# Storing queries and keys transposed as two 64-row halves: splitting before the transposes, not after them

**Trace summary.** The page is one execution under the profiler, slowest core; times in us unless marked ns, Lnnn a source line. Parts: engine busy times, 40 slices in busy tenths (PEclk is TensorE's granted clock), DMA queues, the critical chain, the costliest instruction groups (busy, mean ns, idle before and its releaser), DMA issues. The chain is left out here.

```text
span 3210.4 us, 48830 instructions
## 1 busy us (share of the span) xinstructions
PE 3085.3 (96%) x18258; PEld 2652.5 (83%) x18258; DVE 1902.7 (59%) x3388; ACT 1694.0 (53%) x3148; POOL 1107.0 (34%) x642
## 2 busy tenths in 40 slices
PE   6999999999689998999999999999999999999999
PEld 5887887877589988888888988888898888888998
DVE  2565746457356656666666777777766666653333
ACT  3443443443367764655555666666656555543443
POOL 0331414115236653222323222222223322334665
PEclk9999999999779999999999999999999999998999
DMA  4664736434535553223234322222252333334343
GB/s 147 185 177 131 205 122 177 142 124 131 162 114 180 165 184 121 76 95 103 89 103 136 110 77 90 90 90 86 93 172 83 105 109 101 96 98 141 132 138 115
DMA packets 311387, 400.66 MB, mean 125 GB/s; under 512 B 71073, under 2 KB 225714, under 8 KB 310130
## 3 DMA queue, kind: packets, MB, share of 16 engines
q1 hardware_dynamic: 311154, 397.56, 39.7%
HBM read 339.95 MB, written 57.54 MB: 124 GB/s over the span
## 5 line engine op out<-in xcount | busy, mean ns | idle before, releaser
L1840 POOL TENSOR_TENSOR st_ul<-st_ur,st_uh 128x1024 fp32r<-128x1024 f32 x180 | 430.6, 2414 | 768.7 <-ACT st_uh L1648 768.7
L1847 POOL TENSOR_TENSOR st_dl<-st_dr,st_dh 128x1024 fp32r<-128x1024 f32 x180 | 427.7, 2398 | 684.9 <-ACT st_dh L1658 684.9
L1814 DVE TENSOR_TENSOR st_ya<-st_ya,st_dp 128x512 f32<-128x512 f32 x544 | 369.2, 681 | 102.8 <-PE st_dp L1568 101.3
L1615 ACT ACTIVATE st_a<-st_z 128x512 f32<-128x512 f32 (+3 forms) x336 | 177.2, 527 | 395.3 <-PE st_z L1427 261.4
L1740 DVE TENSOR_TENSOR_SCAN st_g<-st_z,st_g,st_a 128x511 f32<-128x511 f32 (+3 forms) x336 | 371.1, 1104 | 16.0 <-DVE st_g L1733 0.8
L1801 DVE TENSOR_TENSOR st_tl<-st_dp,st_th 128x512 fp32r<-128x512 f32 (+2 forms) x168 | 96.9, 577 | 440.1 <-ACT st_dp L1696 440.1
L1450 PEld LDWEIGHTS st_po<-st_v,st_wt 128*128 128x128 f32 x2256 | 303.4, 195 | 41.2 <-DMA st_v<-out_new_v 18.6
L1568 PE MATMUL st_dp<-st_dh,st_tl 128*128 128x512 f32 x1020 | 336.7, 401 | 0.0
L1568 PE MATMUL st_dp<-st_dh,st_th 128*128 128x512 f32 x1020 | 335.9, 401 | 0.6 <-DVE st_ya L1814 0.6
L1568 PE MATMUL st_dp<-st_dl,st_th 128*128 128x512 f32 x1020 | 335.1, 400 | 0.0
L495 PE MATMUL fr_pj<-fr_wl,fr_xh 128*128 128x512 f32 x816 | 329.8, 404 | 0.0
(11 more groups left out here) (165 smaller groups left out, 5770.8 us busy)
## 6 DMA issues: line engine op xcount, KB each, us to landing
st_ur<-in_w_up SPq DMA_DIRECT2D x75, 1024.0 KB, 5.3
st_dr<-in_w_down SPq DMA_DIRECT2D x75, 1024.0 KB, 4.9
fr_wr<-in_w_in SPq DMA_DIRECT2D x96, 512.0 KB, 4.0
st_ur<-in_w_out SPq DMA_DIRECT2D x10, 1024.0 KB, 5.3
st_dr<-in_w_out SPq DMA_DIRECT2D x10, 1024.0 KB, 5.5
fr_xb<-in_x SPq DMA_DIRECT2D x17, 512.0 KB, 4.5
st_ya<-in_x SPq DMA_DIRECT2D x17, 512.0 KB, 5.8
out_y<-st_ya SPq DMA_DIRECT2D x16, 512.0 KB, 6.7
```

Of the source, the lines that this page charges most:

```text
L1814: dve.tensor_tensor(part, part, dp[:, k % BANKS], ALU.add).then_inc(s_fd, 1)
L1840: pool.tensor_tensor(ul[:, c], ur[:, c], raw(uh[:, c]), ALU.subtract).then_inc(s_ul, 1)
L1847: pool.tensor_tensor(dl[:, k], dr[:, k], raw(dh[:, k]), ALU.subtract).then_inc(s_dl, 1)
```

**Timings so far.**

- time, median of 3 (lowest to highest): 3212.36 us (3212.24 to 3212.61)
- the profiled execution's own time: 3212.24 us
- its span in the trace: 3210.4 us
- mean granted TensorE clock: 0.979 of full speed
- TensorE matmul busy: 3085.3 us, 96% of the span, 18258 instructions
- VectorE busy: 1902.7 us, 59%, 3388 instructions
- ScalarE busy: 1694.0 us, 53%, 3148 instructions
- GpSimd busy: 1107.0 us, 34%, 642 instructions
- DMA, all of it: 400.66 MB, mean 125 GB/s

**Computes.**

```python
D_MODEL, SEQ, DEC_SEQ, PAST_LEN = 1024, 2048, 64, 512
SB_HEADS, SB_HD = 8, 64

def project(x, norm_g, w_in, w_a2, b_a2, q_g, k_g):
    xn = rmsnorm(x, norm_g)
    gq, gk, gv, gate, alr, sq, sk, sv = jnp.split(xn @ w_in, SPLIT_IDX, axis=-1)
    ...
    sb = (rmsnorm(sq.reshape(B, T, SB_HEADS, SB_HD), q_g),
          rmsnorm(sk.reshape(B, T, SB_HEADS, SB_HD), k_g),
          sv.reshape(B, T, SB_HEADS, SB_HD))

def sb_block(q, q_pos, k, v, k_pos):
    z = jnp.einsum('bqhd,bkhd->bhqk', q, k) * SB_HD ** -0.5
    ...
```

**Modification.** The item is split into its high and low part before it is transposed. ScalarE copies the item from SBUF, rounded, into the first half of each head's 128 columns of a new tile (`stk`), and VectorE writes the difference into the second half. TensorE then transposes one head at a time, high and low part together: 8 transposes of 128 by 128 in two pieces, of four heads each, where there were 4 in one. ScalarE copies both banks out and frees them, and one transfer of the whole item replaces four. The buffer of the next item (`nq`) may be overwritten after the split and not only after the transposes.

```diff
--- before.py
+++ after.py
@@ -183,7 +183,7 @@
             for a in range(2):
                 tt.append(Use(self.end(b, 0, 2 + a) + 60, ("alr", b, 0, a), "D"))
         for s in self.items:
-            tt.append(Use(self.item_at(s) + 11000, ("t", self.item[s], 0, 0), "D"))
+            tt += [Use(self.item_at(s) + 11000 + a, ("t", self.item[s], 0, a), "A") for a in range(2)]
         self.tt = Ring(2, tt)
         self.p0, self.T = [], []
         first = [self.start(b, G_GATE, 1) for b in range(NB)] + [self.end_all]
@@ -247,8 +247,8 @@
         ms8 = m.sb("ms8", [P, 2, SB_HEADS])
         r8 = m.sb("r8", [P, 2, SB_HEADS])
         nq = m.sb("nq", [P, 2, 512])
-        sth = m.sb("sth", [P, 2, 4, P], F32R)
-        stl = m.sb("stl", [P, 2, 4, P], F32R)
+        stk = m.sb("stk", [P, 2, SB_HEADS, 2, HD], F32R)
+        stT = m.sb("stT", [P, 2, SB_HEADS, P], F32R)
         ng = m.sb("ng", [P, 2, 512])
         ge = m.sb("ge", [P, 2, 512])
 
@@ -290,7 +290,7 @@
         s_tt, s_tta, s_ttd = m.sem("tt"), m.sem("tta"), m.sem("ttd")
         s_gp, s_gpa, s_gpd = m.sem("gp"), m.sem("gpa"), m.sem("gpd")
         s_ae, s_la = m.sem("ae"), m.sems("la", 2)
-        s_qs, s_qr, s_qp, s_qq, s_qg, s_qh = [m.sem(n) for n in ("qs", "qr", "qp", "qq", "qg", "qh")]
+        s_qs, s_qr, s_qp, s_qq, s_qg, s_qh, s_ql = [m.sem(n) for n in ("qs", "qr", "qp", "qq", "qg", "qh", "ql")]
         s_ck = m.sems("ck", NC)
         s_kd, s_sd, s_ngd = m.sems("kd", 2), m.sems("sd", 2), m.sems("ngd", 2)
         s_ge = m.sem("ge")
@@ -366,9 +366,9 @@
 
             def cache_loads():
                 for t in range(NC):
-                    yield plan.item_at(("c", t)) - 4000 if t < 2 else max(plan.item_at(("c", t)) - 4000, plan.tt.at("t", t - 2, 0, 0) + 500)
+                    yield plan.item_at(("c", t)) - 5000
                     if t >= 2:
-                        sp.wait_ge(s_tt, plan.tt.full("t", t - 2, 0, 0))
+                        sp.wait_ge(s_ql, t - 1)
                     sp.dma_start(nq[:, t % 2], cache_k[t * P:(t + 1) * P].rearrange("p h d -> p (h d)")).then_inc(s_ck[t], 16)
 
             def log_a_stores():
@@ -402,18 +402,15 @@
 
             def transposed_stores():
                 for c, s in enumerate(plan.items):
-                    yield plan.tt.at("t", c, 0, 0) + 2600
-                    sp.wait_ge(s_ttd, plan.tt.freed("t", c, 0, 0))
+                    yield plan.tt.at("t", c, 0, 1) + 2500
+                    sp.wait_ge(s_tta, plan.tt.freed("t", c, 0, 1))
                     if s[0] == "c":
                         dst = kT[:, :, SEQ + s[1] * P:SEQ + (s[1] + 1) * P]
                     else:
                         t = ROWS_BEFORE[s[0]] + s[2]
                         col = NEW_KEY_COL if s[1] == SB_K and t == LAST else t * P
                         dst = (qT if s[1] == SB_Q else kT)[:, :, col:col + P]
-                    dst = dst.rearrange("(a e) (i p) k -> e i p a k", e=2, i=2)
-                    for e in range(2):
-                        for i, part in enumerate((sth, stl)):
-                            sp.dma_start(dst[e, i], raw(part[64 * e:64 * e + 64, c % 2])).then_inc(s_sd[c % 2], 16)
+                    sp.dma_start(dst.rearrange("h p k -> p h k"), raw(stT[:, c % 2])).then_inc(s_sd[c % 2], 16)
 
             def gla_loads():
                 for t, (b, j) in enumerate(tiles):
@@ -461,11 +458,11 @@
 
             Streams(x_loads(), constants(), w_loads(), cache_loads(), log_a_stores(), kept_stores(), key_stores(),
                     transposed_stores(), gla_loads(), gate_loads(), mix_stores(), states()).to(1e12)
-            for s, n, per in ((s_la, TILES, 16), (s_sd, len(plan.items), 64), (s_ngd, len(plan.kept), 16)):
+            for s, n in ((s_la, TILES), (s_sd, len(plan.items)), (s_ngd, len(plan.kept)), (s_kd, TILES)):
                 for q in range(2):
-                    sp.wait_ge(s[q], per * ((n + 1 - q) // 2))
-            for q in range(2):
-                sp.wait_ge(s_kd[q], 16 * sum(s[1] == SB_K and s[0] != "c" and c % 2 == q for c, s in enumerate(plan.items)))
+                    if s is s_kd:
+                        n = sum(i[1] == SB_K and i[0] != "c" and plan.item[i] % 2 == q for i in plan.items) * 2 + q - 1
+                    sp.wait_ge(s[q], 16 * ((n + 1 - q) // 2))
             sp.wait_ge(s_md, 16 * TILES)
             sp.wait_ge(s_so, 32)
 
@@ -511,12 +508,9 @@
                             k = 4 * a + c
                             mm = pe.transpose(bank[:, c * P:(c + 1) * P], xb[:, t % 3, k * P:(k + 1) * P], idt[:])
                     elif kind == "t":
-                        if b < NC:
-                            pe.wait_ge(s_ck[b], 16)
-                        else:
-                            pe.wait_ge(s_qg, b - NC + 1)
+                        pe.wait_ge(s_ql, b + 1)
                         for h in range(4):
-                            mm = pe.transpose(bank[:, h * P:(h + 1) * P], nq[:, b % 2, h * P:(h + 1) * P], idt[:])
+                            mm = pe.transpose(bank[:, h * P:(h + 1) * P], raw(stk[:, b % 2, 4 * a + h]).rearrange("p a d -> p (a d)"), idt[:])
                     elif kind == "alr":
                         half = NTS[b] * P // 2
                         if b == 0 and a == 0:
@@ -704,13 +698,26 @@
                         slot_done(act, s)
                         act.activation(ng[:, q % 2], bank, ACT.Copy).then_inc(s_pja, 1)
 
+            def item_halves():
+                for c, s in enumerate(plan.items):
+                    yield plan.item_at(s) + 6800
+                    if s[0] == "c":
+                        act.wait_ge(s_ck[c], 16)
+                    else:
+                        act.wait_ge(s_qg, c - NC + 1)
+                    if c >= 2:
+                        act.wait_ge(s_tt, plan.tt.full("t", c - 2, 0, 1))
+                    act.activation(stk[:, c % 2, :, 0, :], nq[:, c % 2].rearrange("p (h d) -> p h d", d=HD), ACT.Copy).then_inc(s_qh, 1)
+
             def item_columns():
-                for c in range(len(plan.items)):
-                    yield plan.tt.at("t", c, 0, 0) + 900
-                    if c >= 2:
-                        act.wait_ge(s_sd[c % 2], 64 * (c // 2))
-                    act.wait_ge(s_tt, plan.tt.full("t", c, 0, 0))
-                    act.activation(sth[:, c % 2], tt[:, plan.tt.bank("t", c, 0, 0)].rearrange("p (h k) -> p h k", k=P), ACT.Copy).then_inc(s_qh, 1)
+                for c, s in enumerate(plan.items):
+                    for a in range(2):
+                        yield plan.tt.at("t", c, 0, a) + 900
+                        if a == 0 and c >= 2:
+                            act.wait_ge(s_sd[c % 2], 16 * (c // 2))
+                        act.wait_ge(s_tt, plan.tt.full("t", c, 0, a))
+                        act.activation(stT[:, c % 2, 4 * a:4 * a + 4, :],
+                                       tt[:, plan.tt.bank("t", c, 0, a)].rearrange("p (h k) -> p h k", k=P), ACT.Copy).then_inc(s_tta, 1)
 
             def gla_columns():
                 for t in range(TILES):
@@ -756,7 +763,7 @@
                     for hd in range(GLA_HEADS):
                         act.activation(junk[:, hd], on[:, hd * DV:(hd + 1) * DV], ACT.Square, accum_out=ss4[:, hd:hd + 1]).then_inc(s_ss, 1)
 
-            Streams(constants(), squares(), high_halves(), splits(), softplus(), evacuations(), item_columns(),
+            Streams(constants(), squares(), high_halves(), splits(), softplus(), evacuations(), item_halves(), item_columns(),
                     gla_columns(), decays(), gla_rows()).to(1e12)
 
         @block.vector
@@ -842,7 +849,7 @@
                     r = c - NC
                     yield plan.end(*s) + 4300
                     dve.wait_ge(s_qq, r + 1)
-                    dve.wait_ge(s_tt, plan.tt.full("t", c - 2, 0, 0))
+                    dve.wait_ge(s_qh, c - 1)
                     if kd[c % 2]:
                         dve.wait_ge(s_kd[c % 2], 16 * kd[c % 2])
                     if s[1] == SB_K:
@@ -852,11 +859,11 @@
                                       r8[:, r % 2].unsqueeze(2).to_broadcast([P, SB_HEADS, HD]), ALU.mult).then_inc(s_pjd, 1)
 
             def item_rests():
-                for c in range(len(plan.items)):
-                    yield plan.tt.at("t", c, 0, 0) + 1700
+                for c, s in enumerate(plan.items):
+                    yield plan.item_at(s) + 7600
                     dve.wait_ge(s_qh, c + 1)
-                    dve.tensor_tensor(stl[:, c % 2], tt[:, plan.tt.bank("t", c, 0, 0)].rearrange("p (h k) -> p h k", k=P),
-                                      raw(sth[:, c % 2]), ALU.subtract).then_inc(s_ttd, 1)
+                    dve.tensor_tensor(stk[:, c % 2, :, 1, :], nq[:, c % 2].rearrange("p (h d) -> p h d", d=HD),
+                                      raw(stk[:, c % 2, :, 0, :]), ALU.subtract).then_inc(s_ql, 1)
 
             def products(a, x):
                 for t in range(TILES):
```

**After the run.** New time over old: 1.0066, so slower.

The changed kernel takes 3234.39 us in the median of 6 runs (3231.82 to 3235.83), beside 3212.49 us of the kernel before (3212.24 to 3214.82): 21.9 us more, a ratio of 1.0066 with a 95% interval of 1.0056 to 1.0078. It is slower by 0.66%. The profiled execution took 3235.57 us, its span is 3233.5 us and its mean granted clock 0.979, as before.

The account below looks back on a forecast made before the run. TensorE's in-order queue was taken to bound the front, busy 98.52 us of 100, and added time there to move the stream phase equally: 3212.4 + 16.3 (transposes) + 1.5 (ring 1, split 0.5) = 3230 us, range 3223 to 3239 us.

Parts of the forecast that it names:

- the added transposes: TensorE's queue in the front: four more transposes for each of 38 items, 0.43 us per four, 16.3 us, all on the path.
- The strongest way to the other side: Added transposes fall into TensorE's gaps (some 11 us) and bank waits go: about 2 us left, 3214 us; chance within 0.2% 0.05.
- the second part of it: At the items' PSUM banks: ScalarE alone freeing them takes away the 3.2 us of waits behind x pieces.
- The step on the ring of two PSUM banks: Items' transposes waited behind x pieces three times, 3.2 us; now the second piece waits for the other bank too: 1 us added.
- The step on the split: Split before the transposes leaves their chain less slack, but it stands about two slots ahead: 0.5 us for odd waits.
- The step that put ScalarE's copies off the path: Two more ScalarE copies an item, some 0.6 us each, 46 us over 700 us in which it is half idle: mostly off path.

**Why the prediction was right in its cause and short in its waits.**

The prediction was 3230 us with a range of 3223 to 3239 us; measured were 3234.4 us, inside the range and 4.4 us above the middle. The difference forecast was 17.6 us and the measured one is 21.9 us (ratio 1.0066, 1.0056 to 1.0078). The cause was right; that the number came so near is partly luck. The prediction priced the added transposes at 16.3 us and everything else, the new order of split and read-out, at 1.5 us. With the new order but only half of its transposes, as many as before the change, the kernel took 13.8 us more than before. The total stayed in the range because the two costs cover each other for a good part, and the prediction had not counted on that.

**The main cause.** TensorE sets the time of the front, runs in order, and is handed 152 more transposes, four for each of 38 items. The prediction read 0.43 us for four of them from the starts in the trace of the kernel before; the changed kernel shows 0.44 us, and 38 times that is 16.7 us. The kernel before with nothing changed but the transposes done twice took 15.6 us more (3226.98 beside 3211.37 us, ratio 1.0047, 1.0032 to 1.0062). The transposes by themselves are thus enough for some 15.6 us, the largest share of the 21.9 us. The record of one transpose says 273 ns, and 152 of those would have given 41 us; the distance between starts is 0.11 us. The Trainium skill, TensorE: Matmul & The Clock Gate, Part 4: PE-mode transpose, gives about 275 ns for a 128 by 128 transpose in bf16 in one kernel's context; the records here, of f32, have nearly the same length (273 ns).

**The strongest way to the other side did not come about.** It was that the transposes would fall into TensorE's gaps, so that about 2 us would be left. The doubled transposes in the kernel before show little hidden: they cost 15.6 us of the 16.7 us. Nor did the second part of it come, that ScalarE alone freeing the banks would take away the waits behind x pieces: they are 3.2 us before and after.

**The step on the ring of two PSUM banks was mis-sized: 1 us forecast, about 4 us at one place.** The prediction looked for pieces that collide with x pieces, as the trace of the kernel before shows waits there. It missed one that had no wait before: the first cached item stands behind the last log-decay piece, and VectorE reads that bank out only after three instructions of ScalarE, which stood 3.33 us for a weight transfer before it got to them. With one bank for an item the piece never needed the log-decay piece's bank; with two, the second one does. TensorE stood for 2.18 us, and then seven matmuls ran at a granted clock of 0.51 (1.2 GHz), 0.43 us apart in place of 0.23 us; the two make 4.0 us beyond the 0.44 us. With the cached items planned 1.5 us later the wait was 0.5 us, the clock stayed at 1.00, and that slot's excess over before fell from 4.40 to 1.17 us. The kernel with half of the transposes has the same fall behind a wait of 2.56 us there, and the two variants with all items later have waits of 0.6 and 0.9 us there and no fall. So at this place the fall goes with the long wait. Why it does stays open: waits of 2.15 and 2.48 us elsewhere in those two variants left the clock at 1.00, and other falls come at different places from execution to execution.

**The step on the split was mis-sized too: 0.5 us forecast.** The prediction took the split to be far enough ahead, as the transposes stand two slots behind their slot. But the chain behind a slot runs through three other engines (square on ScalarE, sum on VectorE, power on GpSimd, scale on VectorE, gain on GpSimd), and the change puts ScalarE and VectorE behind it once more: items waited 2.5 us for their split, and the four slots where this stands alone cost 2.2 us beyond their 0.44 us each. With half of the transposes left out, as many as before the change, the wait grew to 7.5 us: at the old pace TensorE reaches the items before their split is ready, and in the changed kernel the added transposes' own time covers a part of that. With the transposes planned 1.5 us later, that kernel took 5.3 us more than before and not 13.8 us, and no item waited for its split.

**The step that put ScalarE's copies off the path, as ScalarE is half idle, was too simple.** Its busy time rose by 38.7 us, and no run tells what that amount costs apart from its place. What the timelines show is the order: the copy for the split waits at the head of the queue for GpSimd (21.9 us in 19 waits in the changed kernel; the kernel before has no such instruction), and what stands behind it waits too. In the changed kernel with all items later TensorE waited 4.0 us, in two waits, for a read-out of ScalarE; the kernel before with all items later has no such wait. The Trainium skill, PSUM — Partial Sum Buffer, Engine vs sequencer instructions, says that the queues of ScalarE, VectorE and GpSimd are strictly first in, first out; the timeline agrees, as the read-out came only behind a copy that stood for 2.78 us and the three activations that follow it.

**What stays open.** The costs overlap. Transposes alone are 15.6 us, new split and read-out alone 13.8 us, both 21.9 us. Taking half of the changed kernel's transposes out gains 8.1 us, though its slots show 16.7 us: the rest turns into waits on other engines, of which the traces name the split (7.5 us) but not every microsecond. The intervals of these runs are some 5 us to either side, so the size of the overlap is rough; that there is one shows in the traces, where the wait for the split is 7.5 us with half of the transposes and 2.5 us with all. How much of the 21.9 us belongs to either cause is a matter of which is taken away first. Three parts of the new order were never changed alone: the place of the copy for the split in ScalarE's queue, the read-out by ScalarE where VectorE freed the bank before, and the one transfer in place of four.

**What to carry to other kernels.**

Price work added to a full in-order engine by the distance between starts, not by the length of a record, and multiply: that term came out well here (0.43 us read and 0.44 us found for four; 16.3 us forecast in all, 15.6 us measured alone). But two costs on the same path need not add up: 15.6 us and 13.8 us alone were 21.9 us together. Then go through every use of a shared ring, also those without a wait today: a piece that takes two banks where it took one depends on a neighbour that it never met before. An engine that is half idle can still cost time if the new instruction waits in its queue ahead of something that the full engine needs.

**What the runs showed of the hardware.**

- One wait of 2.18 us of TensorE was followed by seven matmuls 0.43 us apart, at a granted clock of 0.51 (1.2 GHz); one of 0.5 us at the same place was not. A wait of 2.15 us at another place left the granted clock at 1.00, so the length of the wait alone does not tell.
- Four f32 transposes of 128 by 128 among matmuls of 512 columns cost TensorE 0.44 us, 0.11 us each, at full clock, though the record of each is 273 ns long.
- VectorE's subtraction takes 684 ns in the median from SBUF and took 683 ns from PSUM, so the source made no difference to most of them. Its longest rose from 694 to 1107 ns: two of the 38 took over 1 us (1107 and 1003 ns), and both began while a GpSimd instruction on two SBUF tiles was running; the transposes behind the longer one waited 0.63 us for it. The Trainium skill, SBUF — State Buffer, SBUF: two separate sides, says that a VectorE instruction with two inputs in SBUF and a GpSimd instruction that reads SBUF exclude each other on a shared pair of ports, and that the later one blocks; these two agree with that, but no run here separates it.
- The store of a whole item, 512 KB in one transfer, was issued in 366 to 470 ns and landed in 4.5 us in the median (3.2 to 6.9 us); the quarters, 128 KB over 64 partitions each, took about 620 ns each to issue, and those of the high part landed in 2.9 us in the median (2.4 to 4.1 us).
